# A two-bit threshold search, and the sample group's selection started a stage earlier

## The diff under test

The threshold is found two bits a step, with three candidates, in 16 steps beside the gates, where 32 steps went on through q/k. Marks, choice and ranks of the slots move from the value chunks to q/k tiles 1 to 3, the signs (`oh`) and their sums to q/k tiles 6 and 7 and the value chunks, with `oh` and the sums in other memory. Row numbers (`slots_found`) come with unit 1 instead of 17 and keys from unit 3 instead of 19, one sample every second unit. Value products go with pairs 12 to 15, where pair 15 and the time behind it had them all. Query loads are mixed otherwise with glu loads. Of the last 16 prompt rounds, 11 move into the value stage; the others are spread anew. The bodies of `slots_marked`, `slots_chosen` and `slots_ranked` are the code that stood beside the value chunks, moved.

```diff
-    oh = [over(f"oh{i}", [P, PAGE // OH, P], l_at + i * (PAGE // OH * P * 2), BF16) for i in range(2)]
-    index_beside = {14: (0, 1), 15: (2, 3, 4), 16: (5, 6, 7), 17: (8, 9, 10), 18: (11, 12), 19: (13, 14, 15),
-                    20: (16, 17), 21: (18, 19), 22: (20, 21), 23: (22, 23)}
+    oh = [over(f"oh{i}", [P, PAGE // OH, P], vP_at + i * (PAGE // OH * P * 2), BF16) for i in range(2)]
+    index_beside = {14: (0, 1), 15: (2, 3, 4), 16: (5, 6, 7), 17: (8, 9, 10), 18: (11, 12, 13), 19: (14, 15),
+                    20: (16, 17, 18), 21: (19, 20, 21), 22: (22, 23), 23: ()}
...
-    keys_beside = {19: (0,), 20: (1,), 21: (2, 3), 22: (4,), 23: (5, 6), 24: (7,)}
-    signs_beside = {1: (0,), 2: (1,), 3: (2,), 4: (3, 4), 5: (5,), 6: (6,), 7: (7,)}
+    keys_beside = {3 + 2 * b: b for b in range(DEC)}
+    signs_beside = {6: (0, 1), 7: (2, 3), 8: (4,), 9: (5,), 10: (6,), 11: (7,)}
+    signed_on_act = {4: (0,), 5: (1,), 6: (2,), 7: (3,), 8: (4,), 9: (5,), 10: (6,), 11: (7,)}
...
-                glu_pair(2)
                 sp.wait_ge(rl_used, (TT - 1) * IH)
                 sp.wait_ge(q_held, 16)
                 query(0)
                 query(1)
+                glu_pair(2)
+                for b in (2, 3, 4):
+                    query(b)
                 glu_pair(3)
+                query(5)
+                query(6)
                 glu_pair(4)
-                glu_pair(5)
-                query(2)
-                glu_pair(6)
-                for b in range(3, DEC):
-                    query(b)
-                glu_pair(7)
+                query(7)
+                for m in (5, 6, 7):
+                    glu_pair(m)
...
+                    if u == 3:
+                        weighed_owners(0, 5)
+                    if u == 4:
+                        weighed_owners(5, 11)
+                    if u == 5:
+                        weighed_owners(11, 2 * DEC)
+                    for q in signed_on_act.get(u, ()):
+                        rank_signs(q)
...
+                def signed_sums(q):
+
+                    pe.wait_ge(rv_ready, 1)
+                    pe.wait_ge(oh_ready, q + 1)
+                    for s in range(PAGE // OH):
+                        slot = q * (PAGE // OH) + s
+                        last = mm(PS[:, 3, 1, 32:32 + 4 * DEC], oh[q % 2][:, s, :], rv[:, slot, :], start=(slot == 0),
+                                  stop=(slot == PAGE - 1))
+                    last.then_inc(oh_used, 1)
...
-                    hooks = {3: lambda: count(16 + 2 * u), 7: lambda: count(17 + 2 * u)}
+                    hooks = {}
                     for q, n in enumerate(index_beside[16 + u]):
                         hooks[2 * q] = lambda n=n: index_head(n)
                     if u == 0:
                         hooks[5] = lambda: read_out(3)
+                    if u == 1:
+                        hooks[7] = marked_totals
+                    if u == 2:
+                        hooks[7] = chosen_totals
...
+                    for m, q in enumerate(signs_beside.get(u, ())):
+                        hooks[3 + 4 * m] = lambda q=q: signed_sums(q)
...
+                    for q in signs_beside[8 + j]:
+                        signed_sums(q)
...
-                    summed_signs(p - 1)
-                    if p == PAIRS - 1:
+                    if p == 12:
                         new_values()
                         sample_values(0)
                     if p % 4:
                         fill(first)
-                    if p == 8:
+                    if p == 0:
...
+                    if p > 12:
+                        sample_values(2 * (p - 12))
...
-                sample_values(4)
-                sample_values(6)
...
-                def counted(threshold):
-                    nc.vector.tensor_scalar(counting[:], S[:], threshold, 0.0, ALU.is_ge, ALU.add, accum_out=cnt[:])\
-                        .then_inc(cnt_ready, 1)
-
-                def next_candidates_base():
-
-                    own.wait()
-                    own(nc.vector.scalar_tensor_tensor(based[:], bit[:], 1, found[:], ALU.logical_shift_right, ALU.bitwise_xor))
+                LOWER = float(np.array([0xFFFFFFFF ^ 1 << 30], np.uint32).view(np.float32)[0])
+
+                def counted(thresholds):
+                    for q, threshold in enumerate(thresholds):
+                        i = nc.vector.tensor_scalar(counting[:], S[:], threshold, 0.0, ALU.is_ge, ALU.add,
+                                                    accum_out=cnt[:, q:q + 1])
+                        if q < 2:
+                            own.step(i)
+                    i.then_inc(cnt_ready, 1)
+
+                def candidates():
+                    cand_f = cand[:].bitcast(FP32)
+                    counted([cand_f[:, q:q + 1] for q in range(3)])
 
                 def selection_step(s):
                     dve.wait_ge(tot_ready, s + 1)
-                    total = PS[:, 3, 1, 400:401]
+                    totals = PS[:, 3, 1, 400:403]
                     if s == 0:
-
-                        own.step(nc.vector.tensor_scalar(found[:], total, K, -1.0, ALU.is_ge, ALU.add))
-                        tt(cand[:], found[:], bit[:], ALU.bitwise_xor)
-                        counted(cand[:].bitcast(FP32))
-                        next_candidates_base()
-                        return
-                    stt(taken[:], total, K, bit[:], ALU.is_ge, ALU.mult)
-                    if s == 31:
-                        own.step(nc.vector.tensor_tensor(cand[:], based[:], taken[:], ALU.bitwise_xor))
-                        return
-                    tt(cand[:], based[:], taken[:], ALU.bitwise_xor)
-                    counted(cand[:].bitcast(FP32))
-                    own(nc.vector.tensor_tensor(found[:], found[:], taken[:], ALU.bitwise_xor))
-                    own(nc.vector.tensor_scalar(bit[:], bit[:], 1, None, ALU.logical_shift_right))
-                    next_candidates_base()
+                        own(nc.vector.tensor_scalar(found[:], PS[:, 3, 1, 401:402], K, -1.0, ALU.is_ge, ALU.add))
+                        ts(reached[:], totals, K, None, ALU.is_ge)
+                        tt(steps_up[:], reached[:, 0:1], reached[:, 1:2], ALU.subtract)
+                        tt(steps_up[:], steps_up[:], reached[:, 2:3], ALU.add)
+                        ts(taken[:], steps_up[:], float(1 << 30), None, ALU.mult)
+                        tt(found[:], found[:], taken[:], ALU.bitwise_xor)
+                        tt(cand[:], bits[:], found[:].to_broadcast([P, 3]), ALU.bitwise_xor)
+                    else:
+                        own.step(nc.vector.tensor_scalar(reached[:], totals, K, 0.0, ALU.is_ge, ALU.add, accum_out=steps_up[:]))
+                        stt(taken[:], steps_up[:], 4.0 if s < 15 else 1.0, bits[:, 0:1], ALU.mult, ALU.mult)
+                        if s == 15:
+                            own.step(nc.vector.tensor_tensor(cand[:, 0:1], found[:], taken[:], ALU.bitwise_xor))
+                            return
+                        tt(cand[:], based[:], taken[:].to_broadcast([P, 3]), ALU.bitwise_xor)
+                    candidates()
+                    if s:
+                        own(nc.vector.tensor_tensor(found[:], found[:], taken[:], ALU.bitwise_xor))
+                    if s < 14:
+                        ts(bits[:], bits[:], 2, None, ALU.logical_shift_right)
+                        own(nc.vector.tensor_tensor(based[:], bits[:], found[:].to_broadcast([P, 3]), ALU.bitwise_xor))
...
                     split(chunk('qk', u + 2))
+                    if u == 0:
+                        sample_states()
                     for n in index_beside[16 + u]:
                         head_score(n)
-                    selection_step(16 + 2 * u)
-                    top_rounds(1 + u // 4, (0, 2, 2, 2, 2, 2, 2, 2)[u])
-                    if u == 0:
-                        sample_states()
+                    if u == 1:
+                        slots_marked()
                     if u == 2:
+                        slots_chosen()
+                    if u == 3:
+                        slots_ranked()
+                    if u < 3:
+                        top_rounds(1, (4, 6, 6)[u])
+                    if u == 2:
+                        chosen(1)
                         y_lower(3)
                     if u == 4:
                         sample_rows()
-                    selection_step(17 + 2 * u)
-                    top_rounds(1 + u // 4, (2, 3, 3, 2, 1, 2, 2, 3)[u])
-                    if u == 3:
-                        chosen(1)
+                    if u >= 4:
+                        top_rounds(2, 4)
                 chosen(2)
+                top_rounds(3, 2)
...
                 split(chunk('v', 2))
-                dve.wait_ge(states_sent, 16 * 4)
...
+                top_rounds(3, 3)
...
                 split(chunk('v', 3))
...
+                top_rounds(3, 3)
                 split(chunk('v', 4))
...
+                top_rounds(3, 3)
...
```

(193 more changed lines are left out.)

12 lines of the change are left out of this document (1 added, 11 removed).

## The program it belongs to

```python
u, q, k, v, q_idx, k_idx, w_idx, gate_a, gate_b = jnp.split(h @ w_in, splits, axis=-1)
# branch A: S5 scan of u, then (y @ glu_w) * sigmoid(y @ glu_v)
# branch B, a sample token: 2048 cached keys and the new one
scores = einsum('bqhs,bqh->bqs', relu(einsum('bqhd,bsd->bqhs', q_idx, k_idx_all)), w_idx * IDX_SCALE)
vals, idx = lax.top_k(scores, 256)
k_sel, v_sel = gathered rows of cache_k, cache_v (or the new row)
out = softmax(q . k_sel * ATT_SCALE) . v_sel
# branch B, a prompt token: the same over at most 512 keys, top 128
```

## The kernel as it stood

| what | us |
|---|---|
| median of three executions (2848.25 to 2856.48) | 2852.56 |
| the profiled execution | 2856.4 |
| its span | 2854.7 |
| TensorE matmul busy | 2716.4 (95%) |
| VectorE busy | 1488.7 (52%) |
| ScalarE busy | 1049.5 (37%) |
| GpSimd busy | 381.0 (13%) |

### One profiled run, no edit

How to read it: one execution, slowest core, us unless ns; L and a number is a source line. 1 busy time by engine, 2 the same in 40 slices (tenths; PEclk the granted TensorE clock), 3 DMA queues, 4 the chain that set the end, 5 groups by cost and what they waited for, 6 DMA issues and landing times.

```text
span 2854.7 us, 55239 instructions
## 1 busy us (share of the span) xinstructions
PE 2716.4 (95%) x22435; PEld 2536.2 (89%) x22435; DVE 1488.7 (52%) x3107; ACT 1049.5 (37%) x1895; POOL 381.0 (13%) x432
## 2 busy tenths in 40 slices
PE   6999999999988899999999999989999879999998
PEld 4999998999776799999999999989987759999997
DVE  2322237887868573222473223588878766632334
ACT  4222224555354252222252222255552733422222
POOL 3000002134035120000020000030420540200000
PEclk8999999999998999999999999999999989999999
DMA  6664433322124435445344444251212253323322
GB/s 227 209 209 133 138 104 87 127 67 60 53 79 143 125 91 182 125 128 169 103 121 139 135 130 140 78 159 42 64 53 66 66 166 115 97 84 93 102 68 67
DMA packets 450450, 324.28 MB, mean 114 GB/s; under 512 B 25113, under 2 KB 403345, under 8 KB 449498
## 3 DMA queue, kind: packets, MB, share of 16 engines
q1 hardware_dynamic: 444858, 296.60, 34.9%
q0 software_dynamic: 5408, 25.17, 2.5%
HBM read 310.48 MB, written 11.24 MB: 113 GB/s over the span
## 4 chain that ended last, share of the span: by engine, by line
PE 74%; DVE 15%; DMA 3%; ACT 3%; issue 2%; POOL 1%; SPq 0%; ACTq 0%; DVEq 0%
PE PS L1371 73%; DVE lo_over L2084 1%; DVE score L2618 1%; PE PS L1619 1%; POOL kv L3124 1%; DVE best L2617 1%; DVE W L2548 1%; DVE xT L2175 1%; DMA stage<-in_w_branch_attn 1%; DVE score L2608 1%; DMA mod_stage<-in_mod_w 1%; DVE counting L2355 1%; DVE tmpn L2173 1%; DMA stage<-in_w_in 1%; DVE E L2301 1%
## 5 line engine op out<-in xcount | busy, mean ns | idle before, releaser
L1371 PE MATMUL PS<-h_hi,w_hi 128*128 128x260 f32 (+1 forms) x4000 | 846.0, 290 | 12.6 <-ACT h_hi L938 6.3
L1371 PE MATMUL PS<-h_lo,w_hi 128*128 128x260 f32 (+1 forms) x4000 | 793.8, 283 | 0.7 <-POOL h_lo L3012 0.7
L1371 PEld LDWEIGHTS PS<-h_hi,w_hi 128*128 128x128 f32 (+1 forms) x4000 | 626.1, 189 | 59.4 <-issue 41.6
L1371 PEld LDWEIGHTS PS<-h_lo,w_hi 128*128 128x128 f32 (+1 forms) x4000 | 611.4, 189 | 1.2 <-POOL h_lo L3012 1.1
L1371 PE MATMUL PS<-h_hi,lo_apart 128*128 128x260 f32 x2816 | 576.6, 283 | 0.0
L2084 DVE TENSOR_TENSOR lo_apart<-stage,w_hi 128x1024 fp32r<-128x1024 f32 (+2 forms) x301 | 313.9, 1083 | 273.8 <-ACT w_hi L911 270.6
L1371 PEld LDWEIGHTS PS<-h_hi,lo_apart 128*128 128x128 f32 x2816 | 441.0, 188 | 0.2
L911 ACT ACTIVATE w_hi<-stage 128x1024 fp32r<-128x1024 f32 (+4 forms) x442 | 393.6, 923 | 36.2 <-DMA stage<-in_w_in 15.4
L2227 DVE TENSOR_TENSOR hidf<-sil,PS 128x520 f32<-128x520 f32 x88 | 61.3, 696 | 599.7 <-PE PS L1371 591.7
L1371 PE MATMUL PS<-hid_lo,w_hi 128*128 128x260 f32 x1408 | 283.8, 283 | 0.0
L1371 PE MATMUL PS<-hid_hi,w_hi 128*128 128x260 f32 x1408 | 283.0, 282 | 0.0
(11 more groups left out here) (442 smaller groups left out, 3674.3 us busy)
## 6 DMA issues: line engine op xcount, KB each, us to landing
stage<-in_ffn_in SPq DMA_DIRECT2D x176, 512.0 KB, 4.9
mod_stage<-in_mod_w SPq DMA_DIRECT2D x128, 512.0 KB, 6.3
stage<-in_w_in SPq DMA_DIRECT2D x72, 512.0 KB, 3.8
stage<-in_ffn_out SPq DMA_DIRECT2D x64, 384.0 KB, 3.8
stage<-in_ffn_out SPq DMA_DIRECT2D x64, 320.0 KB, 3.4
mod_open<-in_mod_w SPq DMA_DIRECT2D x16, 512.0 KB, 9.6
stage<-in_w_out SPq DMA_DIRECT2D x16, 512.0 KB, 3.6
x_hold<-xT SPq DMA_DIRECT2D x2, 2080.0 KB, 7.5
```

Of the source, the lines that this page charges most:

```text
L1371: return nc.tensor.matmul(out, lhsT, rhs, start=start, stop=stop)
```

## Expected

TensorE was taken to bound the kernel. A layer wins 25 us and loses 6 in the gates and 6 in new waits: net 13 us, 26 in all, giving 2826 us, range 2806 to 2848.

## Measured

The edit cost 0.85% of the run time.

The changed kernel took 2878.33 us (2876.84 to 2880.64) against 2854.52 us before on the same chip: a ratio of 1.0085, 95% interval 1.0062 to 1.0108. The forecast was 2826 us. It is slower by 24 us.

The account below looks back on a forecast made before the run.

Parts of the forecast that it names:

- the gates were forecast to lose 6 us a layer: Gate stage: three counts a step instead of one make VectorE's groups of four tiles run over, costing 6 us a layer.
- q/k and values were to come out even: q/k and values: 6 us of new waits a layer against some 3 us from fewer counting matmuls and 3 from their waits.
- the attention was to win 19: Attention, a layer: gT wait 8 us, cached values 4, signs and the rest 2, clock 5.
- 1.3 us of counting more on each step: VectorE beside the gates: counts cost 0.35 + 0.08 us each, so a step grows some 1.3 us, sixteen steps 20 us.
- the forecast's 28 us of work in 32: VectorE in the gates: groups of four tiles already hold 28 us of work in 32 and would hold over 33.
- VectorE's 16 us of waiting for totals: Gate stage: VectorE is busy 106.4 of 130.0 us, and 16.2 of the remainder are the wait for the count.
- waits for cached values (4.2 us): Attention: TensorE's waits for cached values, 4.2 us, counted as a gain of 4 us a layer.
- The wait for gT: Attention: 10.5 us of waits, longest 6.2, put down to VectorE standing behind late gathers; 8 us a layer to be won.
- The clock in the attention: Attention: 384 fill matmuls at 307 to 325 ns against 281 to 283 elsewhere; 5 us a layer to be won.
- 6 us a layer of new waits there and for glu loads: New waits for the sign pipeline in q/k and values, and for glu loads queued behind queries: 6 us a layer lost.
- 6 us won on the counts: Sixteen counting matmuls fewer win some 3 us a layer, and their waits for the count another 3.
- The way to a slower kernel that the forecast named: VectorE bounds the whole gate stage, signs hold TensorE at each value chunk: 30 us lost a layer, 2862 us; slower 0.08.

## Review

### Why the prediction was wrong

It forecast 26 us faster, and the kernel became 24 us slower, 25 us a layer off. By stages, the gates were forecast to lose 6 us a layer and lost 13.4 on average; q/k and values were to come out even and lost 7.2; the attention was to win 19 and won 8.5.

- **The main cause is the two-bit step on VectorE, beside the gates.** The kernel before, given only the two more counts and the small operations of such a step, took 2875.3 us (ratio 1.0072, 1.0044 to 1.0100); the whole change took 2878.3 (1.0085). The other effects of the change come near to cancelling: q/k and values lost 7 us a layer and the gates another 3.5, attention and branch won 8.5.

- **The gate stage, 6 us a layer forecast, 13.4 measured: this step failed.** The forecast put 1.3 us of counting more on each step, 20 us a layer, and let VectorE's groups of four tiles run over. But 1.3 us is all three counts at 0.43 us; only two are new, 0.86 us a step and 14 us a layer, and VectorE was busy 12.7 us more in the first layer's gates (117.8 against 105.0). With 0.86 us the forecast's 28 us of work in 32 become 31.4, and nothing would have been lost. The two counts alone cost 7.7 and 6.4 us a layer, so that the 6 us lie near this is luck. With the small operations it was 9.3 and 10.4, and in the changed kernel 13.8 and 13.0. The stage did not fill up: TensorE is held mainly at one place in four tiles (9.3 of its 10.3 us), by VectorE's chain ahead of it. Two terms were put at nothing. One is the small operations of that chain: beside a GpSimd addition `taken`, 0.16 us elsewhere, took 1.04 us, and `cand` behind it 1.18 (before, 0.15 and 1.06). The other is the clock: the waits of about 3 us went with lower grants, and of the 13.8 us in the first layer's gates 5.2 are longer busy time (130.1 us at a grant of 0.96, 124.9 at 1.00 before).

- **Why `taken` slowed is argued, not run by itself.** Before, it read the total from PSUM and one operand from SBUF, and took at most 0.16 us; changed, it reads two from SBUF, and took up to 1.05. Two slow operations stood beside the addition before, too: `cand` ahead of the count and `found` behind it (0.94 us), each with two operands in SBUF. Now both slow ones, `taken` and `cand`, stand ahead of the count, and `found` takes 0.15. The Trainium skill (SBUF — State Buffer, "Who interferes with whom") says that a VectorE instruction with two SBUF inputs contends with a GpSimd instruction that reads SBUF; the trace agrees, as the slow pair ended at 639.64 us and the GpSimd addition at 639.62. This is the likeliest reason for the 3.5 us a layer between 13.4 and the 9.9 of the step's load alone: TensorE's three long waits are 1.3 to 1.5 us longer than with that load, and `taken` and `cand` account for 1.2 of each. A run with `taken` fed from PSUM was not made.

- **Spare time taken for room.** VectorE's 16 us of waiting for totals were counted as room. It still waited 14.7 us there after the change, while TensorE waited 10.3 us for it: the idle time lies in the first tile of each group of four, and the work is needed ahead of the middle of the fourth. Taking the first tile's total five blocks sooner halved VectorE's wait (7.2 us) and left TensorE's waits and the time as they were (2879.3 us).

- **The attention's gain: 19 us a layer forecast, 8.5 measured.** Of the 8.5, 4.4 us are only the eight sign sums (0.55 us each) that moved to q/k and values. The waits for cached values (4.2 us) and for the sample weights (`b`, 2.6 us) did go; one for `own_head` at the end grew from 0.9 to 3.2. The wait for gT (TensorE waiting until VectorE has multiplied a glu result into its gate) was put down to late gathers and forecast to fall by 8 us a layer. It rose from 12.0 to 15.1 us in the first, though the first gather of cached keys came 4 us behind the first eviction of values instead of 59: the query that the keys are multiplied with was loaded behind five output stores, and VectorE waited 4.7 us for it. With the queries ahead of the stores the kernel took 2871.0 us, and attention and branch 5 us a layer less.

- **Keys moved onto the shortest units.** What then remained, 10.7 us of waiting for gT, has VectorE as its bound in part: one key of 2.4 us and one top round of 1.5 us now stand beside pairs of units that mostly need only 128 or 256 columns. With four of the rounds done ahead of the first pair the time was 2864.3 us and the wait 8.9. The rest of this wait was not taken apart.

- **The clock in the attention, forecast to give 5 us, gave none.** The glu products took 325 ns on average after as before; the first half of the attention was granted 0.85.

- **q/k and values, forecast to come out even, lost 7.** The forecast took 6 us a layer of new waits there and for glu loads against 6 us won on the counts. New waits were about right in size: in the first layer the sign pipeline cost TensorE 4.1 us and the marks 1.4, and the waits for counts, 2.8 us there before, went. Of the 7.4 us lost there only 2.7 are idle time. The other 4.7 are busy time that the forecast put at nothing: the moved sign sums brought 4.4 us, and the granted clock, 1.00 before, was 0.94 in q/k and 0.96 in the values.

- **The way to a slower kernel that the forecast named did not come true as it stood.** It had VectorE bound through the whole gate stage and the signs hold TensorE up at each value chunk, 30 us a layer lost. VectorE still waited 14.7 us in the first layer's gates, and the signs held TensorE up twice, 4.1 us together.

### What to carry to other kernels

Halving the steps of a serial search does not halve its cost where each step gets more work on the engine that feeds the bound one: price the new chain from one wait of the bound engine to the next, not against the sum of idle time. When an arrival is brought forward, follow every other operand of the same instruction, to the queue that loads it. A small wait in an almost full engine has a price beyond itself where the clock falls behind it.

### What the runs showed that was not expected

- A 128 x 1 operation on VectorE took 1.04 us instead of 0.16 when both of its inputs were in SBUF and GpSimd was adding 128 x 512 tiles; with one input from PSUM it took 0.15 us in the same place, and the operation behind it, with both in SBUF, 1.06.
- Three waits of 2.9 to 3.5 us in the first layer's gates went with 5.2 us more of busy time for about as many instructions. In one stretch of 8 us TensorE was busy 5.13 us, and the grant was 0.80; in the stretch before, 1.00. The Trainium skill (TensorE: Matmul & The Clock Gate, Part 1) says that the clock has only two levels, 1.2 and 2.4 GHz, so that a grant of 0.80 is a mean over both; the trace agrees as far as it goes, with 0.52, near the lower level, from 756 to 764 us, behind a wait of 1.4 us for the marks.
- The 16 sums of one sign group, 128 x 32 products, took 0.55 us together on TensorE, so a group costs TensorE little wherever it stands; the waits for ScalarE's signs came to 4.1 us a layer.
